# Merging the last mix of a layer with its router, and cutting the attention scores of a unit into other shares

**Trace summary.** One profiled execution on the slowest core, in us unless ns is written; L12 is line 12 of the kernel. 1 busy time (PEld: TensorE's weight loads), 2 busy tenths in 40 slices (PEclk: granted clock), 3 DMA queues, 4 the chain that ended last, 5 costly groups with the idle time before them and its releaser, 6 DMA issues. The chain is left out here.

```text
span 4834.6 us, 59900 instructions
## 1 busy us (share of the span) xinstructions
PE 4252.0 (88%) x22975; PEld 2814.7 (58%) x22975; DVE 2035.6 (42%) x3868; ACT 1064.0 (22%) x2065; POOL 735.0 (15%) x850
## 2 busy tenths in 40 slices
PE   6997889877999798989959998998879865999996
PEld 4664556445878565557438876765656444444442
DVE  1223456135555322557154541211867645333332
ACT  1112345130000111336020002111654310111111
POOL 0110000301111011000200100001630500222221
PEclk8998999988999899999969998999999866999998
DMA  7114110367886413201179975112511105899997
GB/s 247 42 43 120 23 41 20 127 257 269 267 275 216 140 55 104 54 5 43 43 287 354 334 244 171 49 45 83 142 52 57 56 11 225 284 336 334 336 335 243
DMA packets 366737, 769.57 MB, mean 159 GB/s; under 512 B 59604, under 2 KB 136060, under 8 KB 365272
## 3 DMA queue, kind: packets, MB, share of 16 engines
q1 hardware_dynamic: 336920, 653.92, 39.2%
q0 software_dynamic: 23856, 90.19, 7.2%
q10 hardware_dynamic: 5712, 22.02, 1.2%
HBM read 650.62 MB, written 115.45 MB: 158 GB/s over the span
## 5 line engine op out<-in xcount | busy, mean ns | idle before, releaser
L3489 PE MATMUL bexp_gu<-bexp_wu,bexp_xT 128*128 128x512 f32 x512 | 226.8, 597 | 3.1 <-DVE bexp_xT L3509 3.1
L3489 PE MATMUL bexp_gu<-first_wu,bexp_xT 128*128 128x512 f32 x512 | 226.8, 597 | 3.0 <-DVE bexp_xT L3509 3.0
L618 PE MATMUL p_ring<-p_hT,p_wc 128*128 128x256 f32 x1008 | 220.7, 382 | 5.1 <-DMA p_wc<-in_w_in 5.1
L618 PEld LDWEIGHTS p_ring<-p_hT,p_wc 128*128 128x128 f32 x1008 | 193.0, 192 | 31.4 <-issue 5.5
L3516 DVE TENSOR_SCALAR bexp_ex<-bexp_ex 128x512 f32<-128x512 f32 x32 | 15.9, 498 | 369.5 <-ACT bexp_ex L3444 369.5
L626 PE MATMUL p_ring<-p_wt,p_hT 128*128 128x400 f32 (+2 forms) x480 | 170.8, 516 | 0.0
L3489 PEld LDWEIGHTS bexp_gu<-first_wu,bexp_xT 128*128 128x128 f32 x512 | 97.0, 192 | 119.0 <-issue 115.7
L3489 PEld LDWEIGHTS bexp_gu<-bexp_wu,bexp_xT 128*128 128x128 f32 x512 | 96.8, 192 | 118.5 <-issue 118.5
L1110 PE MATMUL l0mla_scores<-l0mla_kT,l0mla_qT 96*128 96x512 f32 (+1 forms) x312 | 142.6, 546 | 21.8 <-DMA l0mla_qT<-RT 15.6
L2019 PE MATMUL l0exp_gu<-l0exp_xT,l0exp_wg 128*128 128x160 f32 x1024 | 154.2, 304 | 4.5 <-DVE l0exp_xT L2063 4.5
L2019 PE MATMUL l0exp_gu<-l0exp_xT,l0exp_wu 128*128 128x160 f32 x1024 | 151.1, 301 | 3.0 <-DMA l0exp_wu<-in_exp_w_up 3.0
(11 more groups left out here) (678 smaller groups left out, 8441.2 us busy)
## 6 DMA issues: line engine op xcount, KB each, us to landing
first_wu<-in_w_expert_up SPq DMA_DIRECT2D x32, 2048.0 KB, 15.7
bexp_wu<-in_w_expert_up SPq DMA_DIRECT2D x32, 2048.0 KB
l0exp_wg<-in_exp_w_gate SPq DMA_DIRECT2D x16, 2048.0 KB, 8.9
l0exp_wu<-in_exp_w_up SPq DMA_DIRECT2D x16, 2048.0 KB
l0exp_wd<-in_exp_w_down SPq DMA_DIRECT2D x16, 2048.0 KB, 12.4
l1exp_wg<-in_exp_w_gate SPq DMA_DIRECT2D x16, 2048.0 KB, 8.9
l1exp_wu<-in_exp_w_up SPq DMA_DIRECT2D x16, 2048.0 KB
l1exp_wd<-in_exp_w_down SPq DMA_DIRECT2D x16, 2048.0 KB, 12.8
```

The source lines that it names most:

```text
L618: mm = nc.tensor.matmul(out[:, i * PC:(i + 1) * PC], wc[:, k, b * 128:(b + 1) * 128], hT[ch % 2][:, k, :], start=(k == 0), stop=(k == KD - 1))
L3489: mm = nc.tensor.matmul(gu[h][:, :], xT[j][:, k, :], wu[j][h][:, k, :], start=(k == 0), stop=(k == KD - 1))
```

**Starting point.**

- time, median of 3 runs: 4824.03 us (4822.68 to 4826.81)
- the profiled execution's own time: 4836.42 us
- its span in the profile: 4834.6 us
- TensorE (PE) busy: 4252.0 us, 88% of the span
- VectorE (DVE) busy: 2035.6 us, 42%
- ScalarE (ACT) busy: 1064.0 us, 22%
- GpSimd (POOL) busy: 735.0 us, 15%
- granted TensorE clock, mean: 0.936 of full speed
- PE busy in 420 to 680 us, in the attention of layer 1: 231.68 of 260 us, clock 0.98
- PE busy in 3910 to 3945 us, the end of the scans: 22.48 of 35 us, clock 0.50
- PE busy in 3945 to 3984 us, `mix_scans`: 32.52 of 39 us, clock 0.89
- PE busy in 3984 to 4036 us, the router's logits: 38.05 of 52 us, clock 0.60
- PE busy in 4036 to 4072 us, the table: 8.76 of 36 us, clock 0.55

**Computes.**

```python
def mla_block(qn, qr, kn, kr, v):                      # layers 1 and 2, 6 heads, blocks of 128 queries
    s = (einsum('bqhd,bkhd->bhqk', qn, kn) + einsum('bqhr,bkr->bhqk', qr, kr)) * MLA_SCALE   # 1,280 keys
    p = softmax(s)
    return einsum('bhqk,bkhd->bqhd', p, v)

# layer 3: three mixers side by side
ya = diff_attention(...)
yb = gla_mixer(...)          # gated linear scans in two directions, 4 heads: out = q exp(b) S + A v, then norm and gate
yn = neighborhood_attention(...)
x = x + mod[:, 2] * (concatenate([ya, yb, yn], axis=-1) @ w_out)
h2 = rms_norm(x, g2) * (1 + mod[:, 4]) + mod[:, 3]
f = hier_moe(h2, ...)        # logits of 4 groups and 32 experts, top 2 of a group's 8, tokens sorted into blocks of 128
x = x + mod[:, 5] * f
return rms_norm(x, final_g)
```

**Modification.**

- Latent scores: in the attention stages with two score buffers, a unit of ten blocks has its scores in three shares of 384, 384 and 512 columns, made by five matmuls (384; 128 and 256; 256 and 256) in place of three.
- `gated_scans`: the early products are spread over levels 3 to 7 in threes, `update` comes before them, the exponentials of the states are issued earlier and in another order, and the outputs are made in four quarters that alternate between two PSUM tiles. The first quarter waits for half of the last level only.
- `mix_scans` and `dispatch` become one stage, `mix_dispatch`. Tile by tile it makes the product, adds it, takes the norm, turns the row and makes its logits. F is written tile by tile. The slot rows are made before the block table, the first two gathers are issued in this stage, and the stage does not wait for the first expert's weights; these lie in memory that X and YA held.
- The convolution in `mix_out` waits for its taps alone and no longer for the gates.
- `gather_norm`: the final norm works in two groups of four tiles, and its gain is loaded after the first tile.

```diff
+    def slots(u):
+        if NBUF == 2 and len(blocks(u)) == TILES:
+            return [[(0, 0, 384)], [(384, 384, 128), (512, 512, 256)], [(768, 768, 256), (1024, 1024, 256)]]
+        return [[piece] for piece in pieces(u)]
...
+                    for at, r, n in slots(u)[i]:
+                        mm = nc.tensor.matmul(scores[u % NBUF][:, at:at + n], qT[p % 2][a][:, row:row + 128], k[:, r:r + n], start=True, stop=True)
+                    if i + 1 == len(slots(u)):
                         mm.then_inc(scored, 1)
...
-                    po.wait_ge(g_in, START + 16 * NCONST)
+                    po.wait_ge(taps_in, START + 16)
...
+        acc = ps("acc", [128, G_HEADS, 512])
+        turnY = acc[:, 3, :].rearrange("p (h n) -> p h n", n=128)
...
+                early(18, 19)
+                for lv in range(3, 7):
+                    done = 19 + 3 * (lv - 3)
                     score(lv, 0)
+                    early(done, done + 1)
                     score(lv, 1)
-                for half in range(2):
-                    if half == 0:
+                    early(done + 1, done + 3)
+                score(7, 0)
+                early(31, 32)
+                score(7, 1)
+                for quarter in range(QUARTERS):
+                    out = (acc, bank)[quarter % 2]
+                    if quarter == 0:
+                        pe.wait_ge(picked, START + 2 * (LV - 1) - 1)
+                        pe.wait_ge(part_taken, START + EARLY)
+                    elif quarter == 1:
                         pe.wait_ge(picked, START + 2 * (LV - 1))
                     else:
-                        pe.wait_ge(taken, START + 1)
-                    for i in range(HALF):
-                        t = half * HALF + i
+                        pe.wait_ge(taken, START + quarter - 1)
+                    for i in range(LT // QUARTERS):
+                        t = quarter * (LT // QUARTERS) + i
...
+                                nc.tensor.matmul(out[:, h, i * G_DV:(i + 1) * G_DV], qb[rows, d, t * CH:(t + 1) * CH], S[rows, d, s, :],
...
+                take_out(0)
+                for quarter in range(1, QUARTERS):
+                    take_out(quarter)
+                    root(quarter - 1)
+                root(QUARTERS - 1)
...
+                def energies(quarter):
+                    o, e, r = views(quarter)
+                    ve.wait_ge(taken, START + quarter + 1)
+                    V_.tensor_tensor(e, o, o, ALU.mult).then_inc(squared, 1)
+                    ve.wait_ge(squared, START + quarter + 1)
+                    V_.tensor_reduce(r, e, AX.X, ALU.add).then_inc(summed, 1)
+                def normalise(quarter):
+                    o, _, r = views(quarter)
+                    tiles = tiles_of(quarter)
+                    ve.wait_ge(rooted, START + quarter + 1)
+                    V_.reciprocal(r, r).then_inc(inverted, 1)
+                    ve.wait_ge(inverted, START + quarter + 1)
+                    V_.tensor_tensor(o, o, r.unsqueeze(2).broadcast_to([128, LT // QUARTERS * G_HEADS, G_DV]), ALU.mult).then_inc(scaled, 1)
+                    ve.wait_ge(scaled, START + quarter + 1)
+                    V_.tensor_tensor(GO[:, tiles, :], GO[:, tiles, :], RG[:, tiles, :], ALU.mult).then_inc(gated_out, 1)
...
+                energies(0)
+                for quarter in range(1, QUARTERS):
+                    energies(quarter)
+                    normalise(quarter - 1)
+                normalise(QUARTERS - 1)
...
+def mix_dispatch(nc, name, GO, wt, gt, X, cols_a, cols_b, w_group, b_group, w_expert, b_expert, consts, XN, F, rows, gates, table, w_up, w_down,
+                 first_w, first_in, first_x, x_in, identity):
...
+                def add_out(n):
+                    ve.wait_ge(projected, START + n + 1)
+                    if n >= 2:
+                        ve.wait_ge(squares, START + n - 1)
+                    V_.tensor_tensor(gated[n % 2][:, :], acc[n % 2][:, :], gt[:, :], ALU.mult).then_inc(gated_s, 1)
+                    ve.wait_ge(gated_s, START + n + 1)
+                    xt = X[:, CTX_TILES + n, :]
+                    V_.tensor_tensor(xt, xt, gated[n % 2][:, :], ALU.add).then_inc(added, 1)
+                def invert(n):
+                    ve.wait_ge(rooted, START + n + 1)
+                    V_.reciprocal(energy[:, n:n + 1], energy[:, n:n + 1]).then_inc(inverted, 1)
+                def modulate(n):
+                    ve.wait_ge(row_turned, START + n + 1)
+                    if n >= 2:
+                        ve.wait_ge(scored, START + n - 1)
+                    for k in range(KD):
+                        V_.tensor_scalar(hT[n % 2][:, k, :], rowT[:, k, :], cols_a[:, k, 0:1], cols_b[:, k, 0:1], ALU.mult, ALU.add).then_inc(h_ready, 1)
+                for n in range(T):
+                    add_out(n)
+                    if n >= 2:
+                        modulate(n - 2)
+                    invert(n)
+                modulate(T - 2)
+                modulate(T - 1)
+                ve.wait_ge(scored, START + T)
+                ve.wait_ge(w_in, START + 80)
+                V_.tensor_tensor(lg[:, :, :], logits[:, 0:T * NL].rearrange("p (t e) -> p t e", e=NL),
+                                 rb[:, :].unsqueeze(1).broadcast_to([128, T, NL]), ALU.add).then_inc(logged, 1)
+                ve.wait_ge(logged, START + 1)
...
+                ve.wait_ge(tabled, START + 1)
+                step(V_.tensor_scalar(rows[:, :], slot_sum[:, 0:MAX_BLOCKS], spare, None, ALU.add))
+                marks["rows"] = count[0]
...
+                for n in range(T):
+                    row = (CTX_TILES + n) * 128
+                    sp.wait_ge(added, START + n + 1)
+                    sp.dma_start(F[row:row + 128, :], X[:, CTX_TILES + n, :]).then_inc(spilled, 16)
+                    if n >= 2:
+                        store(n - 2)
+                store(T - 2)
+                store(T - 1)
+                sp.wait_ge(steps, START + marks["first"])
...
+                    sp.dma_start(first_w[h], w_up[bass.ds(e, 1), :, h * FF:(h + 1) * FF].rearrange("e (k p) n -> p (e k) n", p=128)).then_inc(first_in[h], 16)
+                sp.dma_start(first_w[2], w_down[bass.ds(e, 1), :, :].rearrange("e (k p) n -> p (e k) n", p=128)).then_inc(first_in[2], 16)
+                for j in range(NX):
+                    sp.wait_ge(stored[j], START + 16 * (T // NX))
+            @block.gpsimd
+            def _(po):
+                nc.gpsimd.memset(eps[:, :], EPS).then_inc(eps_made, 1)
+                for j in range(NX):
+                    po.wait_ge(stored[j], START + 16 * (T // NX))
+                po.wait_ge(steps, START + marks["rows"])
+                for j in range(2):
+                    po.indirect_dma_start(first_x[j], None, XN, bass.IndirectOffsetOnAxis(ap=rows[:, j:j + 1], axis=0)).then_inc(x_in[j], 16)
...
+                def root(n):
+                    act.wait_ge(added, START + n + 1)
+                    nc.scalar.activation(gated[n % 2][:, :], X[:, CTX_TILES + n, :], ACT.Square, accum_out=energy[:, n:n + 1]).then_inc(squares, 1)
+                    act.wait_ge(squares, START + n + 1)
+                    nc.scalar.activation(energy[:, n:n + 1], energy[:, n:n + 1], ACT.Sqrt, scale=1.0 / D, bias=eps[:, :]).then_inc(rooted, 1)
+                def scale(n):
+                    act.wait_ge(inverted, START + n + 1)
+                    if n >= NX:
+                        act.wait_ge(stored[n % NX], START + 16 * (n // NX))
+                        act.wait_ge(row_turned, START + n - NX + 1)
+                    nc.scalar.activation(xn[n % NX][:, :], X[:, CTX_TILES + n, :], ACT.Copy, scale=energy[:, n:n + 1]).then_inc(normed, 1)
+                act.wait_ge(eps_made, START + 1)
+                for n in range(T):
+                    take(n)
+                    if n >= 1:
+                        root(n - 1)
+                    if n >= 2:
+                        scale(n - 2)
+                scale(T - 2)
...
+                def turn(n):
+                    if n:
+                        pe.wait_ge(taken, START + n)
+                    for k in range(KG):
+                        tp = nc.tensor.transpose(mixT[:, k, :], GO[:, n, k * 128:(k + 1) * 128], identity[:, :])
+                    tp.then_inc(turned, 1)
+                def project(n):
+                    pe.wait_ge(taken, START + n + 1)
+                    if n >= 2:
+                        pe.wait_ge(gated_s, START + n - 1)
+                    for c in range(2):
+                        for k in range(KG):
+                            mm = nc.tensor.matmul(acc[n % 2][:, c * 512:(c + 1) * 512], mT[n % 2][:, k, :], wt[:, k, c * 512:(c + 1) * 512],
+                                                  start=(k == 0), stop=(k == KG - 1))
+                    mm.then_inc(projected, 1)
+                def turn_row(n):
+                    pe.wait_ge(normed, START + n + 1)
+                    if n:
```

(83 more changed lines are left out.)

349 lines of the change are left out of this document (107 added, 242 removed).

**After the run.** The kernel now needs 1.7% less time.

The changed kernel takes 4742.12 us (median of 4 runs, 4734.32 to 4744.79), the kernel before 4825.42 us (median of 4 runs, 4822.68 to 4827.34). The ratio is 0.9825, 95% interval 0.9808 to 0.9842: 83.3 us less, where 74 us were forecast. The profiled execution took 4743.28 us with a span of 4741.5 us. The one before took 4836.42 us, 11.0 us more than that median, so the spans (93.1 us apart) overstate the gain, and what follows compares stretches.

What follows compares the result with a forecast made beforehand. TensorE was taken as busiest in nearly every stage, but kept waiting from the scans' end to the first expert block. Savings of 13 + 26 + 5 + 8 + 3 + 1 + 18 = 74 us gave 4750 us, range 4725 to 4783 us.

Steps and rivals of the forecast that it cites:

- levels: Levels of the scans: early products spread through them give about 8 us.
- outputs of the scans: End of the scans: quarters start half a level earlier and hide copies, squares and roots; about 13 of 36 us go.
- products and logits: Merged stage behind the scans' outputs: 65 us where 91 us pass before, saving 26 us.
- hand-over to the experts: Behind the table: the gather, issued earlier, lets the experts' first turn come 5 us sooner; the table stays at 35 us.
- the overlap: Scans' end to first expert block: three stages work one after another; merged, a tile takes near 7 us, saving 26 us.
- its 65 us: Merged stage: first product ends after 8.5 us, next seven take about 43 us, last tile's norm, turn and logits 13 us.
- The attention shares: Attention stages: a 512-column share covers a 0.44 us wait, 384-column shares uncover about half; 0.2 us over 96 units, 18 us.
- The final norm: Final norm at the kernel's end: working in two groups saves 3 us.
- the taps: Taps of the convolution: the change there saves 1 us.
- The slow case: Attention units: two more matmuls cost 0.3 us, new waits 0.6 us, 86 us over 96 units: 4836 us; slower: 0.02.

**Why the prediction was right.**

The change made the kernel 83.3 us faster (4825.42 to 4742.12 us, ratio 0.9825), and 4750 us was forecast. The main cause is the last layer between the scans' levels and the first expert product: in the profiles this part gave 68 of the 71 us that were gained from level 1 on (levels 17.3, outputs of the scans 20.5, products and logits 26.2, hand-over to the experts 4.4). Some 22 to 24 of them were gained through TensorE's clock (10.5 in the outputs, 11.9 in products and logits, at most 1.5 in the levels), and the rest by work that no longer waits in a row.

**The place and the mechanism of the overlap held.** The forecast said that three stages pass work along one after another there and that a merged tile costs about 7 us. It takes 6.27 us, and products and logits went from 91.1 to 64.9 us, which is 26.2 us saved where 26 us were forecast. The reason given was only half of it. With the stage cut into two phases again but the border left out, this part took 86.4 us; with useless products that keep the clock high, 74.5 us. So the border gave 4.7 us, the clock 11.9 and the overlap 9.6, taken off in this order. The forecast named a low clock for the turn alone; for logits and products it took rows at the fast pace (1.98 and 3.60 us a tile) without asking what the clock would be. That its 65 us came out to the tenth is luck. The first product came 7.9 us after the stage's start (8.5 forecast), the next seven took 38.9 us (43 forecast), and the end behind them 18.2 us (13 forecast): there the turn of the last tile but one waited 2.64 us, the clock fell from 1.00 to 0.50, and the last two tiles' logits took 6.88 us, where a tile in the middle of the stage takes 1.87 us.

**The outputs of the scans were mis-sized: 13 us forecast, 20.5 us measured (36.0 to 15.5 us).** The forecast counted the earlier start and the hidden copies and roots. These are worth 10 us: with the quarters kept and the clock at 0.50 the stretch took 26.0 us. The other 10.5 us come from the products' pace, 2.96 us a tile before and 1.64 us after. The granted clock was 0.50 before, which is the level of 1.2 GHz; after, it was 1.00 while the products ran, the level of 2.4 GHz, and fell when TensorE had ended them (0.85 over the stretch). A kernel that only adds work shows it: with the old order of the levels the outputs took 26.0 us and the kernel 4767.50 us, and with useless products in the pauses of the levels 15.4 us and 4754.23 us. Both the quarters and the spread early products are needed: with the levels as changed and the outputs in halves the stretch took 35.9 us. The Trainium skill, page "TensorE: Matmul & The Clock Gate", section "HAM oscillation — how this bites in real kernels", says that pauses between bursts of matmuls drop the array to the lower clock, so that the next burst starts slow. The traces agree, and with a shorter pause than the waits of 3 to 5 us in the page's example: with the outputs in halves a wait of 2.65 us in front of them was followed by 35.9 us at 0.50.

**The levels were mis-sized too: 8 us forecast, 17.3 us measured (104.3 to 87.0 us).** The forecast gave 8 us for spreading the early products and no working for it. With the old order put back on TensorE, ScalarE and GpSimd the levels took 103.2 us, so the order is the cause of 16.2 of the 17.3 us. Between the first copies of level 2 and level 3 alone 26.4 us became 16.7 us (9.7 us), and the two levels behind it gave 3.3 and 3.6 us. All this was gained at full clock: before, TensorE ran at 1.00 until level 5, where the long pauses begin.

```profile
3851.00:3880.10 29.10, 26.32 (x180) 13.00 (x180) 20.63 (x12) 6.67 (x7) 17.68 (x14) 1.00 0.05 14
3880.10:3908.60 28.50, 9.74 (x160) 8.27 (x160) 19.32 (x12) 1.91 (x1) 1.21 (x1) 0.56 0.06 24
```

The second line is levels 5 to 7. They took 28.5 us at 0.56 before and 27.0 us at 1.00 after, with the early products now among them. Useless products in the pauses of the old order saved 3.9 us there. So the clock gave the levels 1.5 us at most in the end; its other use is that it is high when the outputs begin.

**The attention shares were mis-sized the other way: 18 us forecast, 10.9 us measured.** With the old pieces put back the kernel took 4750.90 us, 8.8 us more, and the two stages 284.3 and 248.0 us in place of 278.3 and 243.1. The forecast let a share of 512 columns cover the wait of 0.44 us for VectorE's copy and smaller shares uncover half of it elsewhere. Less was uncovered than it took: in 110 us of the attention of layer 2 the waits fell from 8.8 us to under 0.5 us, 0.4 us a unit (in 110 us of layer 1 those before the turns from 10.3 to 3.3 us). What failed is the price of two more matmuls in each unit, which the forecast named in its slow case, at 0.3 us, and put at nothing in its sum. In the same 110 us TensorE's busy time for the scores rose from 56.1 us (124 instructions) to 62.5 us (214). One place of each timeline, first of the old kernel: a 512-column piece, and the turn behind it.

```profile
569.42 1.02 PE L1110 MATMUL l0mla_scores<-l0mla_kT,l0mla_qT 96*128 96x512 f32 x2
...
570.29 0.65 PE L1127 MATMUL l0mla_turned<-identity,l0mla_prob 128*128 128x128 f32 x4
```

Then the changed kernel: 512 columns in two matmuls of 256, and the turn behind it.

```profile
472.72 1.03 PE L1122 MATMUL l0mla_scores<-l0mla_kT,l0mla_qT 96*128 96x256 f32 x4
472.92 0.69 DVE L1266 COPY l0mla_probT<-l0mla_turned 128x512 f32<-128x512 f32 x1 [0.31 <-PE l0mla_turned L1139]
473.76 0.41 PE L1139 MATMUL l0mla_turned<-identity,l0mla_prob 128*128 128x128 f32 x2
```

The turn starts 0.87 us behind the one and 1.04 us behind the other; both turns also follow the end of a copy within 0.2 us, so this pair of places is an example and not the price. The price is an estimate from the whole stage: in layer 2 a pair of units (248.0 and 243.1 us over 24 pairs) lost some 0.83 us of waits (8.8 us in 110, at 10.33 us a pair) and 0.20 us of time (10.33 to 10.13 us), so that four more matmuls took back 0.6 us, 0.15 us each. TensorE was the busiest engine there, and most of its waits were exchanged for the additional matmuls.

**The small terms.** These have no experiment of their own, but the seven profiles with the change agree on them within 1.1 us. The hand-over to the experts gave 4.4 us of 5: the wait for the gather fell from 10.86 to 6.22 us, while the table, forecast to stay at 35 us, went from 35.1 to 37.6 us. The final norm gave 1.4 us of 3, and the taps 4.9 us in layer 1 where 1 us was forecast: GpSimd's first product there began 20.7 us after the taps' load was issued, behind the load of the gates, and now 14.0 us after it. In layer 2 the same stretch did not change (77.0 and 77.5 us).

The slow case, in which two more matmuls and new waits in each unit cost more than the last layer gives back, had the price of the matmuls right (0.3 us a unit), but its new waits of 0.6 us did not come: the old ones went, 0.4 us a unit.

**The total was near in part because errors cancelled.** Outputs, levels and taps were put 20.7 us too low together, the attention, the final norm and the hand-over 9.3 us too high. The 74 us are 9 us short of the 83.3 us measured, and the clock, which no term had, is larger than this difference.

**What to carry to other kernels.**

Where matmuls come in bursts between short waits, read the granted clock of each stretch before pricing it: the same products, a tile of the scans' outputs, took 2.96 us at 0.50 and 1.64 us at full clock, and a later stretch pays for the wait of an earlier one. If there is real work that can be moved into such pauses, it pays twice, once where it stood and once as clock; and useless products in the pauses are a cheap test of how much the clock is worth (13 us in the scans here, 9 us in the router's part). Cutting a matmul to cover a wait is not free on the engine that is already the busiest.

**What the runs showed of the hardware that was not expected.**

With the scans' outputs in halves, a wait of 2.65 us of TensorE, in front of which the clock had been 1.00 for 49.9 us, was followed by 35.9 us at 0.50, though TensorE then issued 12 us of products without a pause, twice. The changed kernel ran the same products for 12 us at 1.00 when they began without that wait: they kept a high clock and did not bring back a low one. In the same way, with the merged stage cut into a phase of products and one of turns and logits, the second phase stayed at 0.50 for 42.2 us with TensorE busy for 38.8 of them; with a useless product beside each tile's logits the phase was at 1.00 and 5.02 us a tile became 3.89. A busy TensorE is thus no sign of a high clock, and the clock did not come back by itself in a stretch of either kind. What the chip asks for to raise it was not measured.

The runs also scatter more in the first 3,700 us than the effects in question: the first copy of level 1 began between 3774.1 and 3782.7 us in six profiles of kernels that do nearly the same up to there. Comparing stretches of the profiles removed this.
